# A squared-ReLU MLP on one core: which engine makes the inner tiles, which makes the low parts of combined blocks, and where the modulation tiles are multiplied

### What does this kernel compute?

```python
def _mlp(h, w1, w2):
    return jnp.square(jax.nn.relu(h @ w1)) @ w2
...
cond_x = jax.nn.silu(c)
cond_c = jax.nn.silu(c_ctx)[None]
...
sx1, cx1, gx1, sx2, cx2, gx2 = jnp.split((cond_x @ ada_w[i] + ada_b[i])[:, None, :], N_MOD, axis=-1)
sc1, cc1, gc1, sc2, cc2, gc2 = jnp.split((cond_c @ ada_w[i] + ada_b[i])[:, None, :], N_MOD, axis=-1)
...
x = x + gx2 * _mlp(_modulate(_rms(x, norm_mlp_g[i]), sx2, cx2), mlp_w1[i], mlp_w2[i])
ctx = ctx + gc2 * _mlp(_modulate(_rms(ctx, norm_mlp_g[i]), sc2, cc2), mlp_w1[i], mlp_w2[i])
```

### What does the change do?

The inner tile's square is now made by ScalarE, in place, behind its ReLU, and ScalarE gives back the PSUM right after the ReLU. The low parts of the combined blocks are made by VectorE instead of GpSimd, behind the modulation tiles of the same step. The 48 modulation tiles of the last block are dealt out as 2 each in steps 2 to 7, then 1, 2, 2, 2 in each group of four up tiles from 8 to 27, and one in step 29; so 12, 7, 7, 7, 7, 7, 1 before the seven groups of products, and none behind.

```diff
--- before.py
+++ after.py
@@ -116,7 +116,7 @@
     "s_plain_hi": ("floor", 1),
     "s_raw_hi": ("lam_exp", 1),
     "s_raw_lo": ("gate_rows", 1),
-    "s_relu": ("gates_pe", 1),
+    "s_hidden": ("gates_pe", 1),
     "s_tile_hi": ("gate_cols", 1),
     "s_tile_lo": ("gate_cols_pe", 1),
     "s_weights": ("m_mb", 4),
@@ -129,7 +129,7 @@
 
 
 S_ADA = {}
-for _t, _n in zip(range(3, 32), (1, 1, 1, 2, 2) + (1,) * 9 + (2, 2, 3, 2, 2, 2, 3) + (2,) * 8):
+for _t, _n in zip(range(2, 32), (2,) * 6 + (1, 2, 2, 2) * 5 + (0, 1)):
     S_ADA[_t] = tuple(range(144 + sum(map(len, S_ADA.values())), 144 + sum(map(len, S_ADA.values())) + _n))
 
 
@@ -598,10 +598,7 @@
 
         def hidden_ready(engine, t):
 
-            if t < 2:
-                engine.wait_ge(S("early_done"), t + 1)
-            else:
-                engine.wait_ge(S("bank_read"), up_job(t) + 1)
+            engine.wait_ge(S("s_hidden"), again("s_hidden", t + 1))
 
         def pair_slot(q):
 
@@ -811,10 +808,6 @@
                     pool.tensor_tensor(WLU[:, slot, 3:7], SS4[q % 2][:], WHU[:, slot, 3:7].bitcast(F32), ALU.subtract)\
                         .then_inc(S("lo_done"), 1)
 
-                def combined_low(g, i):
-                    pool.wait_ge(S("s_comb_hi"), again("s_comb_hi", 2 * g + i + 1))
-                    pool.tensor_tensor(HCl[:, 3:7, i], TT4[:], HCh[:, 3:7, i].bitcast(F32), ALU.subtract).then_inc(S("s_comb_lo"), 1)
-
                 def up_low(t):
                     lo(up_job(t), t % 4, up_job(t) % 2)
 
@@ -833,14 +826,10 @@
                     if n < 4:
                         up_low(n + 4)
                     elif n == 28:
-                        combined_low(g, 0)
-                        combined_low(g, 1)
                         pair_low(4 * g)
                     elif n < 28:
                         if u < 2 and n >= 8:
                             up_low(n + 2)
-                        if u < 2:
-                            combined_low(g, u)
                         if u == 2:
                             pair_low(4 * g)
 
@@ -1435,7 +1424,13 @@
                         act.wait_ge(S("s_tile_lo"), again("s_tile_lo", 2 * (g - 1) + u // 2 + 1))
                     x, c = (SB[t][:, 0:T], SB[t][:, T:TC]) if t < 2 else (PAIR[t % 2][:, P:P + T], PAIR[t % 2][:, P + T:P + TC])
                     act.activation(HF[:, u, 0:T], x, ACT.Relu, bias=BSUM[:, t, 0:1] if t < 2 else 0.0)
-                    act.activation(HF[:, u, T:TC], c, ACT.Relu, bias=BSUM[:, t, 1:2] if t < 2 else 0.0).then_inc(S("s_relu"), 1)
+                    at = steps.mark(act.activation(HF[:, u, T:TC], c, ACT.Relu, bias=BSUM[:, t, 1:2] if t < 2 else 0.0))
+                    act.wait_ge(S("act_step"), at)
+                    if t < 2:
+                        act.sem_inc(S("early_done"), 1)
+                    else:
+                        act.sem_inc(S("bank_read"), 5 if t >= 8 and S_JOBS[S_UP[t] - 1][0] == "down" else 1)
+                    act.activation(HF[:, u], HF[:, u], ACT.Square).then_inc(S("s_hidden"), 1)
 
                 for kind, n in S_JOBS:
                     if kind == "down":
@@ -2790,15 +2785,6 @@
 
             def s_mlp_dve():
 
-                def hidden(t):
-                    u = t % 4
-                    dve.wait_ge(S("s_relu"), again("s_relu", t + 1))
-                    x, c = (SB[t][:, 0:T], SB[t][:, T:TC]) if t < 2 else (PAIR[t % 2][:, P:P + T], PAIR[t % 2][:, P + T:P + TC])
-                    for w, (part, cols) in enumerate(((x, slice(0, T)), (c, slice(T, TC)))):
-                        ins = dve.scalar_tensor_tensor(out=HF[:, u, cols], in0=part, scalar=BSUM[:, t, w:w + 1] if t < 2 else 0.0,
-                                                       in1=HF[:, u, cols], op0=ALU.add if t < 2 else ALU.max, op1=ALU.mult)
-                    ins.then_inc(S("early_done" if t < 2 else "bank_read"), 1)
-
                 def combined(g, i):
                     at_least(dve, S("s_comb_lo"), again("s_comb_lo", 2 * g + i))
                     if g and i == 0:
@@ -2817,6 +2803,10 @@
                     dve.tensor_tensor(HCl[:, 0, i], HF[:, 2 * i, 0:HALF_TC], HCh[:, 0, i].bitcast(F32), ALU.subtract)
                     dve.tensor_tensor(HCl[:, 1:3, i], HF[:, 2 * i + 1].rearrange("p (h n) -> p h n", h=2), HCh[:, 1:3, i].bitcast(F32),
                                       ALU.subtract).then_inc(S("s_tile_lo"), 1)
+
+                def combined_low(g, i):
+                    dve.wait_ge(S("s_comb_hi"), again("s_comb_hi", 2 * g + i + 1))
+                    dve.tensor_tensor(HCl[:, 3:7, i], TT4[:], HCh[:, 3:7, i].bitcast(F32), ALU.subtract).then_inc(S("s_comb_lo"), 1)
 
                 def weights(q):
                     g, d = divmod(q, 4)
@@ -2890,8 +2880,6 @@
                                 read(4 * g + e, name)
                         if d < 2:
                             weights(n + 2)
-                        if d == 3:
-                            dve.sem_inc(S("bank_read"), 4)
                         continue
                     g, u = n // 4 - 1, n % 4
                     if n in (4, 5) or 8 <= n < 28 and u < 2:
@@ -2906,8 +2894,10 @@
                         tile_low(g, u)
                     if n == 28:
                         tile_low(g, 0)
+                        combined_low(g, 0)
                         combined(g, 1)
                         tile_low(g, 1)
+                        combined_low(g, 1)
                         weights(4 * g)
                     if n == 29:
                         weights(4 * g + 1)
@@ -2922,7 +2912,8 @@
                         if m % 4 == 0 and m > 144:
                             ada_out(m - 4)
                         ada_mul(m)
-                    hidden(n)
+                    if n in (4, 5) or 8 <= n < 28 and u < 2:
+                        combined_low(g, u)
                 plain_low(31)
                 ada_out(NADA - 4)
                 dve.wait_ge(S("s_read"), again("s_read", 28 * S_GROUPS))
```

### What does the profiler show before the change?

The page is one execution under the profiler, slowest core; times in us unless marked ns, Lnnn a source line. Parts: engine busy times, 40 slices in busy tenths (PEclk is TensorE's granted clock), DMA queues, the critical chain, the costliest instruction groups (busy, mean ns, idle before and its releaser), DMA issues. The chain is left out here.

```text
span 2814.8 us, 37528 instructions
## 1 busy us (share of the span) xinstructions
PE 2730.3 (97%) x13862; PEld 2341.3 (83%) x13862; DVE 1759.2 (63%) x2771; ACT 1097.4 (39%) x1763; POOL 1243.5 (44%) x603
## 2 busy tenths in 40 slices
PE   7999999999999999999999899989899999999999
PEld 5877788888777788888999899889898977888887
DVE  7757477765456599977335888787773587442111
ACT  4345433334565533234223322222243348543222
POOL 3542654446422644446223455545455233344443
PEclk9999999999999999999999999999999999999999
DMA  7450255543422355542111322333232122122222
GB/s 279 158 194 31 91 196 189 202 152 119 149 68 71 105 194 184 198 157 82 60 53 61 120 90 98 119 121 120 86 113 79 60 91 75 60 91 96 97 98 90
DMA packets 92577, 330.52 MB, mean 117 GB/s; under 512 B 10372, under 2 KB 11140, under 8 KB 92296
## 3 DMA queue, kind: packets, MB, share of 16 engines
q1 hardware_dynamic: 81216, 289.14, 29.9%
q10 hardware_dynamic: 11208, 39.33, 4.2%
HBM read 324.76 MB, written 2.10 MB: 116 GB/s over the span
## 5 line engine op out<-in xcount | busy, mean ns | idle before, releaser
L745 POOL TENSOR_TENSOR WL<-RAW,WH 128x1024 fp32r<-128x1024 f32 x364 | 906.1, 2492 | 1200.5 <-ACT WH L1069 683.8
L1144 ACT ACTIVATE WH<-RAW 128x1024 fp32r<-128x1024 f32 x164 | 172.7, 1053 | 206.4 <-PE pair L2050 151.6
L1069 ACT ACTIVATE WH<-RAW 128x1024 fp32r<-128x1024 f32 x169 | 178.1, 1055 | 128.2 <-DMA RAW<-in_wst 65.9
L2612 DVE SCALAR_TENSOR_TENSOR XT<-pair,GATE,XT 128x512 f32 (+1 forms) x92 | 69.0, 750 | 225.5 <-PE pair L2050 191.3
L2431 DVE CUSTOM_DVE_ANT_0 ADA<-ADA,CB 128x1024 f32<-128x1024 f32 x80 | 139.0, 1741 | 102.7 <-DMA ADA<-in_ast 100.8
L2050 PE MATMUL pair<-Hh,WH 128*128 128x512 f32 x432 | 168.5, 390 | 2.3 <-DVE Hl L912 2.3
L2050 PE MATMUL pair<-Hh,WL 128*128 128x512 f32 x432 | 168.1, 389 | 0.0
L2050 PE MATMUL bank<-U1h,WL 128*128 128x512 f32 x432 | 168.1, 389 | 0.0
L2050 PE MATMUL bank<-U1l,WH 128*128 128x512 f32 x432 | 168.1, 389 | 0.0
L2050 PE MATMUL pair<-Hl,WH 128*128 128x512 f32 x432 | 168.1, 389 | 0.0
L2050 PE MATMUL bank<-U1h,WH 128*128 128x512 f32 x432 | 168.1, 389 | 0.0
(11 more groups left out here) (540 smaller groups left out, 7362.4 us busy)
## 6 DMA issues: line engine op xcount, KB each, us to landing
RAW<-in_wst SPq DMA_DIRECT2D x394, 512.0 KB, 3.3
ADA<-in_ast SPq DMA_DIRECT2D x144, 512.0 KB, 4.6
ADA<-in_ast ACTq DMA_DIRECT2D x48, 512.0 KB, 3.3
NB<-in_nbias ACTq DMA_DIRECT2D x8, 768.0 KB, 4.4
XT<-in_xt SPq DMA_DIRECT2D x8, 256.0 KB, 13.1
STRIP<-in_strip ACTq DMA_DIRECT2D x8, 256.0 KB, 2.8
CB<-in_cb ACTq DMA_DIRECT2D x4, 512.0 KB, 4.5
out_xt<-XT SPq DMA_DIRECT2D x8, 256.0 KB, 2.0
```

Source lines behind the costliest of these rows:

```text
L745: pool.tensor_tensor(WL[:, s4], RAW[:, s2], WH[:, s4].bitcast(F32), ALU.subtract)\
L1069: act.activation(WH[:, u], RAW[:, u % 2], ACT.Copy).then_inc(S("hi_done"), 1)
L1144: act.activation(WH[:, c % 4], RAW[:, c % 2], ACT.Copy).then_inc(S("hi_done"), 1)
L2612: ins = dve.scalar_tensor_tensor(out=flat(XT[:, ds(jl, 1)]), in0=bank[:], scalar=gate_of(jl), in1=flat(XT[:, ds(jl, 1)]), op0=ALU.mult, op ...
```

### How long did it take before?

| what | value |
|---|---|
| time, median of 3 runs | 2818.4 us (2817.34 to 2820.61) |
| the profiled execution: its own time, its span | 2816.66 us, 2814.8 us |
| busy over the span: TensorE, VectorE, ScalarE, GpSimd | 2730.3, 1759.2, 1097.4, 1243.5 us |
| busy in the MLP of block three (1560 to 2085 us): the same four | 482.46, 422.81, 156.07, 259.81 us |
| modulation tiles before product group 0, 1, ..., 6, and behind it | 7, 4, 4, 8, 9, 8, 4, and 4 |

### What happened to the run time?

Change in run time: -1.3%.

The kernel took 2780.7 us (median of 4 runs, 2779.17 to 2784.67) against 2817.9 us before (2817.02 to 2820.61): a ratio of 0.9869, with a 95% interval of 0.9852 to 0.9886. So it is 37 us faster; 2797 us was forecast, with 2784 to 2813 us as the range.

The account below looks back on a forecast made before the run. TensorE was taken as the bound, 482 of 525 us busy in the MLP, losing time to late VectorE. Terms -21 (groups 3 to 6), -1 (groups 1, 2), +4 (group 0), -3 (clock) gave -21 us: 2797 us, range 2784 to 2813.

Parts of the forecast that it names:

- the term for TensorE's clock: TensorE's granted clock drops after long stops; fewer stops were to give back about 3 us.
- What counts is VectorE's queue ahead of each group of products: In the MLP, TensorE's 28.0 us and 9.5 us of waits both mean in-order VectorE comes late out of the up stretch.
- Taking over GpSimd's work unloads VectorE: Low parts add 3.6 us a group, but up to 3.3 us of stall twice a group goes; VectorE gains 5 to 7.
- Groups 3 to 6 lose nearly all of their stops, 21 us: At groups 3 to 6, of stops of 6.6, 6.1, 3.9 and 9.2 us, about 21 us together were to go.
- Groups 1 and 2, "three more tiles each (3.5 us)": Groups 1 and 2 get three more tiles each, 3.5 us, paid by the stall: 1 us gained at most.
- Group 0 loses 4 us: Group 0: 12 us of wide tiles and 3.6 us of low parts against 6 us squares, 6 us stalls; loses 4 us.
- The other side, 2828 us: Group 0's modulation tiles wait for loads, stall moves to other VectorE work: loses 15 us, rest gains 5; slower overall 0.07.
- ScalarE "has room": ScalarE gains 0.8 us of work a tile and has room for it.

### Why was the prediction right in direction and too small?

The main cause: TensorE waited in this MLP for VectorE, which works in order and came late out of each stretch of four up tiles to read P1, the first product of a group of down jobs; P6, the third, has to wait for that read. The change takes two things out of that queue. With the low parts of the combined blocks moved from GpSimd to VectorE alone the kernel took 2790.8 us against 2817.5 (26.7 us gained); with the squares moved to ScalarE alone it took 2797.1 us (20.4 us gained); with both, and the modulation tiles dealt out as before, 2782.6 us (34.9 us gained). They overlap by 12 us, as both shorten the same queue. The new deal adds nothing that can be measured (2780.7 against 2782.6 us, with overlapping runs).

The forecast was 2797 us, the kernel took 2780.7 us, and the step that failed is the term for TensorE's clock: 3 us were put down for it, and it brought about 14.

Point by point:

- *"What counts is VectorE's queue ahead of each group of products"*: right. The time without a matmul fell by 22.9 us; TensorE's waits for VectorE's read of P1 fell from 28.0 to 13.2 us, and at groups 2 to 5 no stop of over 0.5 us is left. But the queue is not only work: part of it is waiting for the load of a modulation tile, which the prediction named for group 0 alone. In the kernel before VectorE waited 2.95 us for one just ahead of the stop of 6.57 us:

```profile
1819.83 1.23 DVE L2871 CUSTOM_DVE_ANT_0 ADA<-ADA,CB 128x1024 f32<-128x1024 f32 x1 [2.95 <-DMA ADA<-in_ast]
```

- *Taking over GpSimd's work unloads VectorE*: right, and shown. A multiply of VectorE beside a GpSimd operation took 4.53 us instead of 1.22. Moved alone, the low parts added 24.5 us of work and VectorE was busy for 8.5 us less. With the tiles dealt out as before, six extra GpSimd operations whose result nobody read made the kernel 15 us slower (2797.6 against 2782.6 us) and stretched multiplies beside them to 3.62 and 3.77 us. The Trainium skill, on the page "SBUF — State Buffer", section "Who interferes with whom", says that a VectorE instruction with two SBUF inputs contends with a GpSimd instruction that reads SBUF. By that rule the trace agrees: the multiply, which reads two SBUF tensors, waits for the whole of GpSimd's operation, while VectorE's reads out of PSUM, with one SBUF tensor, took their 0.62 us beside a running GpSimd operation (in the kernel with the extra operations, VectorE's read at 1878.69 us; GpSimd worked there from 1877.17 to 1881.34 us).
- *"Fewer stops give back about 3 us"* of clock: this is the term that failed. TensorE was busy for 14.5 us less with the same 13862 matmuls, nearly five times the forecast, and 11.5 of the 16 us that were missing are this. The stops, the other terms of the sum, were forecast as 18 us net and measured 22.9.
- *Groups 3 to 6 lose nearly all of their stops, 21 us*: right in the kernel after, where 25.8 us became 0.9. The deal's part in it was taken back elsewhere: with both moves and the tiles dealt out as before, stops of 3.99 to 6.18 us stay at groups 3, 4 and 6, but group 1 has none and group 0 one of 1.00 us, so the total is nearly the same. With only one of the two moves the new deal seems to cost some 3 us, which is near the spread of the runs: 2799.8 against 2797.1 us with the squares moved alone, 2793.9 against 2790.8 us with the low parts moved alone.
- *Groups 1 and 2, "three more tiles each (3.5 us)"*: this working is wrong for group 2. Its stretch gives up four wide tiles of 2.4 us for seven narrow ones of 1.22 us, so it has 1.2 us less to do; its stop of 2.05 us went, and that of group 1 grew from 2.05 to 3.10 us. That the stops of the two together came out 1 us shorter at most, as forecast, is luck.
- *"Group 0 loses 4 us"*: too small, the right way. From the MLP's first matmul (1534.01 us before, 1532.93 us after) to P1 of group 1 it lost 6.6 us; its stop at P6 grew from 5.32 to 9.80 us. VectorE could not start on the twelve wide tiles before 1572.26 us, after 11.5 us of waiting for the conditioning vector. The first wide multiply of the kernel before began at 1572.89 us, and the squares of inner tiles 0 to 2 had run ahead of it, from 1565.03 us on; taking these away gave VectorE only more waiting, so part of the 6 us of squares in this term was no saving.
- *The other side, 2828 us*: group 0 did lose, but from P1 of group 2 to the end of the span 44.9 us were gained (1068.55 us before, 1023.65 after).
- *ScalarE "has room"*: right. Its 25.4 us of added work cost TensorE little: 5.0 us of waits on its queue with the new deal, nearly all before group 0, where ScalarE itself sat waiting for VectorE before it could load modulation tiles, and 1.5 us with the tiles dealt out as before.

How the clock term comes about. TensorE's matmuls behind the stop of 6.57 us in the kernel before (start, duration; timeline):

```profile
1822.58 0.69 PE L2308 MATMUL bank<-HCh,WHU 128*128 128x384 f32 x1 [6.57 <-DVE XT L2853]
...
1825.94 0.52 PE L2308 MATMUL pair<-HCl,WHU 128*128 128x384 f32 x1
1826.26 0.41 PE L2308 MATMUL pair<-HCh,WLU 128*128 128x384 f32 x1
1826.51 0.33 PE L2308 MATMUL pair<-HCh,WHU 128*128 128x384 f32 x1
```

Eleven matmuls start about 0.32 us apart there, and from the twelfth or so on 0.17 us. Each stretch of the kernel before in which TensorE worked with a granted clock of 0.50 (us, PE busy and matmuls, granted clock, DMA share, GB/s):

```profile
1616.10:1621.60 5.50, 5.50 (x17) 0.50 0.26 86
1751.40:1754.70 3.30, 3.30 (x12) 0.50 0.08 32
1822.50:1826.40 3.90, 3.83 (x12) 0.50 0.28 109
1895.40:1901.50 6.10, 6.08 (x19) 0.50 0.34 109
1966.50:1969.70 3.20, 3.15 (x10) 0.50 0.36 142
2019.80:2024.00 4.20, 4.17 (x12) 0.50 0.65 219
2082.50:2085.80 3.30, 3.30 (x12) 0.50 0.00 0
2109.70:2116.50 6.80, 6.76 (x24) 0.50 0.46 154
sum 36.30, PE 36.09; mean PE 4.51
```

and of the kernel after:

```profile
1623.00:1626.90 3.90, 3.84 (x12) 0.50 0.40 134
1691.90:1695.20 3.30, 3.30 (x12) 0.50 0.42 151
sum 7.20, PE 7.14; mean PE 3.57
```

A granted clock of 0.50 is the lower of the engine's two levels, 1.2 GHz. Of the 0.32 us from one start to the next 0.15 us are lost by it, so the 36.1 us of the kernel before cost about 17 us and the 7.1 us of the kernel after about 3. The difference, some 13.5 us, is nearly all of the 14.5 us. Eight such stretches became two, as eight times TensorE had stopped for 1.8 to 7.2 us ahead of one and twice it still did (9.80 and 3.10 us). One stretch costs 1.5 to 3.2 us, and not in proportion to the stop: the most, 6.8 us at the lower level, came behind a stop of 2.38 us, after the MLP, where the clock was 0.84 over 20 us and the kernel before took 705.1 us from there to its end against 701.9 after. The Trainium skill, "TensorE: Matmul & The Clock Gate", section "What's actually happening", says that "the default state is throttled, and activity releases the throttle"; by that rule the trace agrees, with 0.50 behind the stop and 0.97 over the matmuls that follow without a break:

```profile
1826.00:1832.00 6.00, 6.00 (x35) 0.97 0.27 89
```

### What carries over to other kernels?

When VectorE bounds the start of a stage, look for its two-input operations that start while GpSimd is at work: here such a multiply ended 1.1 us after GpSimd's operation did, so the rest of that operation stood in VectorE's queue. Taking an operation over from GpSimd can then shorten the queue even though it adds work. Price a stop of TensorE with the clock behind it: here 22.9 us less idle time came with 14.5 us less busy time. Dealing filler work out more evenly pays only if the stretch that gets more of it has room; here it moved 14 us of stops from one end of the stage to the other. And see whether the engine in question works or waits for a load: with three tiles in one step VectorE waited up to 5.0 us for the third.

### What did the runs show of the hardware that was not expected?

- The stall does not depend on the data: subtractions of one fixed table from itself (2.75 and 3.48 us) held VectorE's multiply up like the real low parts of 4.55 us did, until 1.08 us after their own end. The 3.48 us one began 0.35 us after a VectorE multiply and was itself longer by 0.73 us, so the hold seems to go both ways; only this pair was read for it. What starts first matters in the kernel after too: low parts of VectorE that began 0.1 to 0.4 us into a GpSimd operation took 3.95 us, and those during which one began 1.75 us.
- Equal stops did not cost the same clock. Of two stops of 2.05 us in the kernel before, the one at group 2 lies in a stretch with a granted clock of 0.89 (1742 to 1758 us), the one at group 1 in a stretch with 1.00 (1674 to 1690 us). The kernel after kept 1.00 behind the MLP in spite of a stop of 2.85 us there, where the kernel before dropped to 0.84 behind one of 2.38 us. With the tiles dealt out as before, an equal stop of 2.85 us lies in a stretch with 0.50 (2077.3 to 2080.6 us). What decides it is not shown.
